# A long convolution's complex product cut into column pieces, one of them given to GpSimd

### Which function is being tuned?

```python
def _fft_conv(z, kspec):
    l = z.shape[1]
    zs = jnp.fft.rfft(z, n=2 * l, axis=1)
    return jnp.fft.irfft(zs * kspec[None], n=2 * l, axis=1)[:, :l]
# order-2 Hyena: y = x2 * (h2 * (x1 * (h1 * v + d1 v)) + d2 (...))
```

### What does the change do?

The hunks below are, in this order, the shared product, GpSimd's program, TensorE's `inverse` and VectorE's `multiply`. The 512 columns of a product are cut, in the order in which TensorE visits the banks, into a piece of 256 (two banks), one of 128 and one of 128. VectorE computes the first two pieces, one after the other, each with its own six instructions and its own `hy_a`. GpSimd computes the third with the same six instructions, after a wait for `hy_spd`, and raises `hy_pool`. TensorE waits for each piece at the bank where it is first needed; for half 0 the wait for `hy_spd` and the 18 idle products are gone, for half 1 the 8 idle products stay.

```diff
+        def spectrum_product(eng, fc, cols, step):
+            parts = lambda t: t.rearrange("p (a b) n -> p a b n", a=2)[:, :, :, cols]
+            z, k, pt, y, zs = ZS[:, fc], KS[:, fc], PT2[:, :, cols], YT[:, :, cols], ZS[:, fc, :, cols]
+            step(eng.tensor_tensor(pt, zs, k[:, :, cols], ALU.mult))
+            step(eng.tensor_tensor(y[:, 0:2], pt[:, 0:2], pt[:, 2:4], ALU.subtract))
+            step(eng.tensor_tensor(parts(PT2[:]), parts(z), parts(k)[:, ::-1], ALU.mult))
+            step(eng.tensor_tensor(y[:, 2:4], pt[:, 0:2], pt[:, 2:4], ALU.add))
+            eng.tensor_tensor(zs[:, 0:2], y[:, 0:4:2], y[:, 1:4:2], ALU.add)
+            return eng.tensor_tensor(zs[:, 2:4], y[:, 0:4:2], y[:, 1:4:2], ALU.subtract)
...
+                if st.kind == "hyena":
+                    for o in range(2):
+                        n = 2 * st.layer + o
+                        pool.wait_ge(kf_k, n + 1)
+                        for fc in range(2):
+                            pool.wait_ge(hy_spd, 2 * n + fc + 1)
+                            spectrum_product(pool, fc, spectrum_columns(st, n)[2], pool_step).then_inc(hy_pool, 1)
...
                     for fc in range(2):
-                        pe.wait_ge(hy_spd, 2 * n + fc + 1)
-                        keep_clock((ACC[:, bank_order(st, n)[0], :], MIX[:, 0, :])[fc], (18, 8)[fc])
-                        pe.wait_ge(hy_a, 2 * n + fc + 1)
-                        for m in bank_order(st, n):
+                        if fc:
+                            pe.wait_ge(hy_spd, 2 * n + fc + 1)
+                            keep_clock(MIX[:, 0, :], 8)
+                        for at, m in enumerate(bank_order(st, n)):
+                            if at == 0:
+                                pe.wait_ge(hy_a, 4 * n + 2 * fc + 1)
+                            if at == 2:
+                                pe.wait_ge(hy_a, 4 * n + 2 * fc + 2)
+                            if at == 3:
+                                pe.wait_ge(hy_pool, 2 * n + fc + 1)
...
-                    step(v.tensor_tensor(PT2[:], z, k, ALU.mult))
...
-                    v.wait_ge(hy_a, 2 * n + fc + 1)
+                    for half in range(2):
+                        spectrum_product(v, fc, spectrum_columns(st, n)[half], step).then_inc(hy_a, 1)
```

Beside this, six semaphores on which GpSimd's loads land (memory, positions, second parameters, filter network, decays, filter weights) become one, `side_landed`, and every wait on them becomes a wait for the running total. VectorE's wait for the decays thereby becomes a wait for the filter weights too:

```diff
-                v.wait_ge(kf_dec, 16 * (L + 1))
+                v.wait_ge(side_landed, filters_in(L))
```

More of the change, by code:

```diff
@@ L582, in build @@
         x_landed = [sem(f"x_landed{i}") for i in range(3)]
-        mem_landed = sem("mem_landed")
+        side_landed = sem("side_landed")
+        MEM_IN, POS_IN, PAR2_IN = 32, 48, 80
+        net_in = lambda layer: PAR2_IN + 96 * layer + 32
+        filters_in = lambda layer: PAR2_IN + 96 * layer + 96
         w_landed = [sem(f"w_landed{i}") for i in range(2)]
@@ L620, in build @@
         out_done = sem("out_done")
-        pos_landed = sem("pos_landed")
         angle_ready = sem("angle_ready")
@@ L647, in build @@
         ml_diag = sem("ml_diag")
-        par2_landed = sem("par2_landed")
         cv_center = sem("cv_center")
@@ L692, in build @@
         dn_oc = sem("dn_oc")
-        hy_w = sem("hy_w")
         hy_m = sem("hy_m")
@@ L701, in build @@
         x_back = sem("x_back")
-        kf_dec = sem("kf_dec")
-        kf_w = sem("kf_w")
         kf_grown = sem("kf_grown")
@@ L719, in build @@
         hy_a = sem("hy_a")
+        hy_pool = sem("hy_pool")
+        hy_pool_step = sem("hy_pool_step")
         hy_y = sem("hy_y")
@@ L778, in bank_order, with spectrum_columns @@
             return (2, 3, 0, 1) if turned else (0, 1, 2, 3)
+        def spectrum_columns(st, n):
+            order = bank_order(st, n)
+            return slice(order[0] * P, order[0] * P + 2 * P), slice(order[2] * P, order[2] * P + P), slice(order[3] * P, order[3] * P + P)
+        def spectrum_product(eng, fc, cols, step):
[7 more added lines that the diff above has]
+            return eng.tensor_tensor(zs[:, 2:4], y[:, 0:4:2], y[:, 1:4:2], ALU.subtract)
         def causal_scores(h):
@@ L931, in _ @@
         def _(pool):
+            pool_step = Steps(pool, hy_pool_step)
             pool.wait_ge(x_landed[1], 16)
@@ L934, in _ @@
             pool.wait_ge(w_landed[1], 16)
-            pool.dma_start(MEM[:], memT).then_inc(mem_landed, 16)
-            pool.dma_start(POOLW[:], poolw).then_inc(mem_landed, 16)
+            pool.dma_start(MEM[:], memT).then_inc(side_landed, 16)
+            pool.dma_start(POOLW[:], poolw).then_inc(side_landed, 16)
             for st in stages:
@@ L939, in _ @@
                     pool.wait_ge(block_done, st.b0)
-                    pool.dma_start(POSI[:], pos).then_inc(pos_landed, 16)
+                    pool.dma_start(POSI[:], pos).then_inc(side_landed, 16)
                 if st.kind == "linear" and st.name == "ffn1_gu":
                     pool.wait_ge(block_done, st.b0)
-                    pool.dma_start(PAR2[:], params2).then_inc(par2_landed, 16)
-                    pool.dma_start(CON2[:], consts2).then_inc(par2_landed, 16)
+                    pool.dma_start(PAR2[:], params2).then_inc(side_landed, 16)
+                    pool.dma_start(CON2[:], consts2).then_inc(side_landed, 16)
                 if st.kind == "delta":
@@ L980, in _ @@
                     pool.wait_ge(block_done, st.b0 - 8)
-                    pool.dma_start(WMLP[:], filters[l][:, 0:192]).then_inc(hy_w, 16)
-                    pool.dma_start(FEAT[:], feats).then_inc(hy_w, 16)
+                    pool.dma_start(WMLP[:], filters[l][:, 0:192]).then_inc(side_landed, 16)
+                    pool.dma_start(FEAT[:], feats).then_inc(side_landed, 16)
                     pool.dma_start(x_kept, X[:]).then_inc(x_out, 16)
@@ L987, in _ @@
                     wout = filters[l][:, 192:].rearrange("p (b o n) -> p b o n", b=2, o=2)
-                    pool.dma_start(DEC[:], decays).then_inc(kf_dec, 16)
+                    pool.dma_start(DEC[:], decays).then_inc(side_landed, 16)
                     for k in range(2):
-                        pool.dma_start(WF[0:64, :, k, :], wout[:, 0]).then_inc(kf_w, 16)
-                    pool.dma_start(WF[64:P, :, 0, :], wout[:, 1]).then_inc(kf_w, 16)
-                    pool.wait_ge(kf_w, 48 * (l + 1))
+                        pool.dma_start(WF[0:64, :, k, :], wout[:, 0]).then_inc(side_landed, 16)
+                    pool.dma_start(WF[64:P, :, 0, :], wout[:, 1]).then_inc(side_landed, 16)
+                    pool.wait_ge(side_landed, filters_in(l))
                     pool.tensor_tensor(WF[64:P, :, 0, :], WF[64:P, :, 0, :], grow[64:P].unsqueeze(1).to_broadcast([64, 2, S]), ALU.mult)\
@@ L1196, in pe_norm @@
                 if st.gain == "ffn1n0":
-                    pe.wait_ge(par2_landed, 32)
+                    pe.wait_ge(side_landed, PAR2_IN)
                 if st.paired and not st.late:
@@ L1235, in pe_even @@
             def pe_even(st):
-                pe.wait_ge(mem_landed, 32)
+                pe.wait_ge(side_landed, MEM_IN)
                 pe.wait_ge(mem_dve, 3)
@@ L1632, in pe_net @@
                 if st.step == 0:
-                    pe.wait_ge(hy_w, 32 * (st.layer + 1))
+                    pe.wait_ge(side_landed, net_in(st.layer))
                     rhs, rows = FEAT[:], 33
@@ L2044, in memory_squares @@
             def memory_squares():
-                act.wait_ge(mem_landed, 32)
+                act.wait_ge(side_landed, MEM_IN)
                 for half in range(2):
@@ L2349, in dve_linear @@
                 if st.feeds and st.feeds.fused:
-                    v.wait_ge(par2_landed, 32)
+                    v.wait_ge(side_landed, PAR2_IN)
                     final, second = PAR[:, pcol["final"][0]:pcol["final"][0] + KD], PAR2[:, pcol["ffn1n0"][0]:pcol["ffn1n0"][0] + KD]
@@ L2742, in dve_rope @@
                 if st.step == 0:
-                    v.wait_ge(pos_landed, 16)
+                    v.wait_ge(side_landed, POS_IN)
                     step(v.tensor_copy(ANG[:, 0, :], POSI[:]))
@@ L3166, in multiply @@
                 def multiply(n, fc):
-                    z, k = ZS[:, fc], KS[:, fc]
-                    turned = k.rearrange("p (a b) n -> p a (b n)", a=2)[:, ::-1]
-                    step(v.tensor_tensor(PT2[:], z, k, ALU.mult))
[L3171 to L3176, removed]
-                    v.wait_ge(hy_a, 2 * n + fc + 1)
+                    for half in range(2):
+                        spectrum_product(v, fc, spectrum_columns(st, n)[half], step).then_inc(hy_a, 1)
                 for o in range(2):
```

### What does the profiler show before the change?

The page is one execution under the profiler, slowest core; times in us unless marked ns, Lnnn a source line. Parts: engine busy times, 40 slices in busy tenths (PEclk is TensorE's granted clock), DMA queues, the critical chain, the costliest instruction groups (busy, mean ns, idle before and its releaser), DMA issues.

```text
span 3823.0 us, 43694 instructions
## 1 busy us (share of the span) xinstructions
PE 3710.3 (97%) x17964; PEld 3007.1 (79%) x17964; DVE 2048.9 (54%) x2527; ACT 1089.4 (28%) x1199; POOL 69.4 (2%) x80
## 2 busy tenths in 40 slices
PE   9999999989999999999999999999999998999998
PEld 8878888856778887888876678888888875778887
DVE  6564434563654445443766764434443766665443
ACT  3342222242432222222343222222222343322221
POOL 0000000000000000000110000000000102000000
PEclk9999999999999999999999999999999999999999
DMA  4212222110222222222412222222222413122221
GB/s 150 100 66 99 96 94 99 62 39 24 88 95 99 96 92 94 92 94 105 141 37 94 80 83 93 99 95 95 95 96 92 147 60 100 67 77 88 99 94 72
DMA packets 67766, 343.04 MB, mean 90 GB/s; under 512 B 23748, under 2 KB 23748, under 8 KB 32048
## 3 DMA queue, kind: packets, MB, share of 16 engines
q1 hardware_dynamic: 61872, 303.25, 22.4%
q0 software_dynamic: 5760, 37.86, 2.6%
HBM read 324.31 MB, written 16.78 MB: 89 GB/s over the span
## 4 chain that ended last, share of the span: by engine, by line
PE 88%; DVE 8%; ACT 2%; issue 1%; DMA 0%; SPq 0%; DVEq 0%; ACTq 0%
PE ACC L1003 26%; PE ACC L1004 25%; PE ACC L1005 25%; PE ACC L1669 1%; PE ACC L1497 1%; PE MIX L1497 1%; DVE WL L2340 1%; DVE PT L3172 0%; DVE PT L3170 0%; PE MIX L1724 0%; PE ACC L1411 0%; PE MIX L1462 0%; PE ACC L1010 0%; PE MIX L1423 0%; PE ACC L1657 0%
## 5 line engine op out<-in xcount | busy, mean ns | idle before, releaser
L1003 PE MATMUL ACC<-HH,WH 128*128 128x512 f32 (+1 forms) x3322 | 1305.6, 393 | 18.9 <-DVE X L2439 5.3
L1004 PE MATMUL ACC<-HL,WH 128*128 128x512 f32 (+1 forms) x3322 | 1290.4, 388 | 0.0
L1005 PE MATMUL ACC<-HH,WL 128*128 128x512 f32 (+1 forms) x3322 | 1290.4, 388 | 0.0
L2340 DVE TENSOR_TENSOR WL<-RAW,WH 128x2048 fp32r<-128x2048 f32 x291 | 667.4, 2293 | 445.7 <-ACT WH L1836 445.2
L1003 PEld LDWEIGHTS ACC<-HH,WH 128*128 128x128 f32 x3322 | 625.7, 188 | 165.0 <-issue 17.7
L1004 PEld LDWEIGHTS ACC<-HL,WH 128*128 128x128 f32 x3322 | 625.7, 188 | 130.3 <-issue 5.0
L1005 PEld LDWEIGHTS ACC<-HH,WL 128*128 128x128 f32 x3322 | 625.7, 188 | 128.5
L1836 ACT ACTIVATE WH<-RAW 128x2048 fp32r<-128x2048 f32 x291 | 554.7, 1907 | 599.3 <-PE ACC L1005 591.0
L2449 DVE TENSOR_TENSOR SG<-ACC,RS 128x512 f32<-128x512 f32 x132 | 91.3, 692 | 626.8 <-PE ACC L1005 626.6
L1005 PE MATMUL ACC<-HIDH,WL 128*128 128x512 f32 x1056 | 411.3, 389 | 0.0
L1004 PE MATMUL ACC<-HIDL,WH 128*128 128x512 f32 x1056 | 411.3, 389 | 0.0
(11 more groups left out here) (529 smaller groups left out, 2907.2 us busy)
## 6 DMA issues: line engine op xcount, KB each, us to landing
RAW<-wall SPq DMA_DIRECT2D x260, 1024.0 KB, 4.7
RAW<-wall SPq DMA_DIRECT2D x24, 768.0 KB, 4.1
KR<-spectra POOLq DMA_DIRECT2D x4, 2048.0 KB, 9.0
x_kept<-X POOLq DMA_DIRECT2D x2, 2048.0 KB, 6.8
FWK<-mats POOLq DMA_DIRECT2D x4, 1024.0 KB, 5.5
spectra<-SQ POOLq DMA_DIRECT2D x8, 512.0 KB, 3.0
spectra<-T POOLq DMA_DIRECT2D x8, 512.0 KB, 3.4
X<-x_kept POOLq DMA_DIRECT2D x2, 2048.0 KB, 14.5
```

What stands on the lines that cost most here:

```text
L1003: pe.matmul(out_ap, wh, hh, start=first, stop=False)
L1004: pe.matmul(out_ap, wh, hl, start=False, stop=False)
L1005: return pe.matmul(out_ap, wl, hh, start=False, stop=last)
L2340: v.tensor_tensor(WL[n % 2][:], RAW[n % 2][:], WH[n % 2][:], ALU.subtract).then_inc(w_lo, 1)
```

### What were the times without the change?

| what | value |
|---|---|
| median of 3 runs | 3822.77 us (3822.53 to 3825.59) |
| span of the profiled execution, which is its own time | 3823.0 us |
| TensorE busy | 3710.3 us (97%) |
| VectorE busy | 2048.9 us (54%) |
| ScalarE busy | 1089.4 us (28%) |
| GpSimd busy | 69.4 us (2%) |
| mean granted clock of TensorE | 0.987 of full |

### What was predicted before the run?

The prediction took VectorE's unbroken chain from first multiply to last gate product as the bound; losses of 1.1 and 2.3 us per layer's two convolutions, over two layers, made 6.9 us: 3830 us, range 3817 to 3846.

### What happened to the run time?

Run time stayed within half a per cent, up by 0.15%.

The changed kernel takes 3829.87 us (median of 20 runs, 3822.05 to 3834.85) against 3822.84 us before (median of 20 runs, 3816.56 to 3831.81): 7.0 us more by the medians. The ratio is 1.0015 (5.7 us), with a 95% interval of 1.0009 to 1.0021, which is 3.4 to 8.0 us: a small loss, clear of zero and under the 0.2% that a single comparison tells from no change. A run's own time is about 1.8 us over its span (3831.51 for the profiled execution, whose span is 3829.7); the table before the prediction calls the span the execution's own time, which it is not. The two profiled spans differ by 6.7.

A forecast was written before the change was run, and what follows sets the result against it.

The forecast's parts named there:

- VectorE's shorter product: VectorE's multiply without GpSimd beside it: first piece 5.25 us, second 3.1, so 8.35 us a half instead of 9.5.
- rival 1: In the products GpSimd and VectorE take no turns; half 1's first piece at 16.0, 22.8 us gained, 3800 us; chance 0.13.
- The turns: In the products GpSimd and VectorE alternate whole instructions; VectorE loses 0.94 us per 512 elements, 0.38 per 256; chance 0.65.
- The ends: Last gate products of a layer's two convolutions: 32.75 against 31.67 and 34.25 against 31.91, losses of 1.1 and 2.3 us.
- TensorE's gaps: TensorE idle before its inverses: 4.2 us before half 0, 3.6 before half 1, lowering the clock; inverses 8.6 and 8.62 us.
- My sign for this step: In the changed kernel's profile, TensorE's half-1 inverse should still start at a granted clock of 0.5.
- keep the port: VectorE gets the port each time, GpSimd only in the combine and after both halves; 3838 us; chance 0.07.
- Short GpSimd instructions: In the products, GpSimd's 256-element instructions hold VectorE 1.12 us like those of 512; 3846 us; chance 0.15.
- the two bounds: GpSimd's hold on VectorE in the products: 256 elements costing as much as 512 (3846.5 us), or reading only (3821.5 us).
- The lower bound: GpSimd holds the port only for reading, 0.85 us for 512 elements and 0.43 for 256; 3821.5 us.
- The edits at no cost: Merged semaphore's wait covered by over 160 us; other waits ask for the same transfers; TensorE's three added waits, 0.04 us each, inside gaps.

The follow-up runs named there:

- the fills: The changed kernel with GpSimd's six product instructions replaced by six fills with zero, the third piece left unmultiplied: 3799.03 us, ratio 0.9940 to before.
- the run with one input: The changed kernel with GpSimd's six product instructions made one-input copies with a factor, the third piece left unmultiplied: 3809.86 us, ratio 0.9966 to before.

### Why was the prediction right, point by point?

**VectorE's shorter product.** Undisturbed the first piece was to take 5.25 us and half 1's first piece to come at 16.0; with the fills it came at 15.87, and the time was 3799.03 where rival 1 had 3800. So the cut was costed rightly, and what rival 1 lacked was its condition.

**The turns.** Of the five stretches of a first piece, 0.94, 0.38, 0.94, 0.38 and 0.48 were forecast, and 0.95, 0.41, 0.95, 0.40 and 0.51 came (L790 to L794 above): 3.22 against 3.1. The first piece was ready at 8.50 instead of 8.35, half 1's at 22.86 instead of 22.6. GpSimd's sixth held VectorE for 0.51 where 0.38 stood; there, too, VectorE's instruction follows the one before it without a wait, which the forecast had allowed for in one pair only.

**The ends.** The second convolution: 34.25 forecast, 34.19 measured. The first: 32.75 forecast, 33.28 measured; 0.25 of this is the later first piece, 0.25 the half-1 inverse, for which I had taken 8.62 us and which took 8.86. Twice the sum of the two losses is 7.8 us, not 6.9. The spans differ by 6.7 and the medians by 7.0; what gave back about 1 us outside the convolutions is not to be told from the scatter between runs. That 6.9 and 7.0 lie so close is therefore in part luck: what the runs bear out is a loss of 3.4 to 8.0 us, and the stretches and ends above are the better evidence for the mechanism.

**TensorE's gaps.** The half-0 inverse was priced at 8.6 us and took 9.75, after 4.43 us without work. As forecast it cost nothing: the idle products behind it ended at 2161.01 and half 1's first piece was complete at 2163.69. The gap before half 1 was 2.74 instead of 3.6 us. The windows show the clock (eighth figure):

```profile
2161.00:2163.70 2.70, 0.01 (x1) 0.00 (x0) 2.67 (x4) 0.00 (x0) 2.62 (x3) 1.00 0.00 0
2163.70:2165.00 1.30, 1.26 (x6) 1.13 (x7) 1.26 (x2) 0.00 (x0) 0.57 (x1) 1.00 0.00 0
2165.00:2166.40 1.40, 1.40 (x5) 1.14 (x4) 1.33 (x3) 0.00 (x0) 0.00 (x0) 0.50 0.00 0
```

It still was at the full level when the inverse began and fell 1.3 us into it. My sign for this step, a granted clock of 0.5 at the start of the half-1 inverse, did not come as stated; its cost did. That a gap of some 3 us must lower the clock was taken from the earlier trace rows alone: in the run with one input an inverse kept its pace after 2.84 us (7.24).

**The rivals.** VectorE did not keep the port: GpSimd's instructions took 1.05 to 2.3 us, one VectorE instruction's wait and their own work, and none waited for two. Short GpSimd instructions did not cost as much as long ones: 0.40 to 0.51 us against 0.95. Taking the price between the two bounds from the row with the same operation was the choice that carried the number. The lower bound had scaled the one-input row up to two inputs, 0.85 us for 512 elements. Its pace is about right for one input (0.42 us in the run with one input), but two inputs held VectorE for more than twice that, since it lost 0.95 us beside what its own end and restart covered.

**The edits at no cost.** The merged semaphore: no wait appeared, though its time alone leaves a cost of up to 6.5 us open. The 18 removed idle products: putting them back did not make the kernel faster (3833.23 against 3829.87 us, with intervals that overlap). The waits at the banks: TensorE never waited for the second piece or for GpSimd; every idle stretch of the inverse stands ahead of its first bank.

### What carries over to other kernels?

Before giving part of a VectorE step to GpSimd, look in the trace for a place where both ran with all inputs in SBUF: if an instruction there is longer than its median by the rest of the other's length, the two engines' times add up, and GpSimd, the slower one, should get work only beside VectorE instructions that read PSUM, or should stay idle. Cut only the half whose late hand-over the chain runs through: this alone was worth 9 us here, although its lead over cutting both halves is inside the intervals. In that kernel the idle products ran straight into the work and its clock stayed up; no run takes those 8 away, so what they are worth is not shown. An early hand-over pays only as far as the engine that produces it is not also the one that consumes the result.

### What did the runs show of the hardware that I had not expected?

GpSimd's one-input instruction of 512 elements held VectorE out for 0.42 of its 1.49 us, while a two-input product of the same size held it for nearly all of its 1.27. The length of GpSimd's instruction is therefore no measure of what it costs VectorE; the number of its SBUF inputs is the better one in these rows. And TensorE's clock level did not follow the gap alone. In the kernel without GpSimd the half-1 inverse came after 2.06 us without work in all four convolutions. It ran at full pace in the first (3.72 us a piece) and took 8.89 or 8.90 us in the other three, in the second at a mean granted clock of 0.63 in its first microsecond and 0.50 in the next. With one input an inverse took 8.83 us after a gap of 1.99 in one layer and 7.15 in the other, and after 2.84 us 7.24 in one and 8.85 in the other. In the change the clock fell 1.3 us into the work after 2.74, and after 4.23 to 5.29 us the inverse lost 1.8 to 2.6 us (8.96 to 9.75 us). What decides beside the gap is not shown by these runs.
